# PEER channel mixer of a hybrid decoder step: u tiles of the experts started during top-k, v steps eight steps later, gates built in one fp32 pass and kept in DRAM

**Profile.** How to read it: one execution, slowest core, us unless ns; L and a number is a source line. 1 busy time by engine, 2 the same in 40 slices (tenths; PEclk the granted TensorE clock), 3 DMA queues, 4 the chain that set the end, 5 groups by cost and what they waited for, 6 DMA issues and landing times.

```text
span 2890.3 us, 55547 instructions
## 1 busy us (share of the span) xinstructions
PE 2478.7 (86%) x21845; PEld 2339.2 (81%) x21845; DVE 1940.0 (67%) x2565; ACT 1022.2 (35%) x1156; POOL 473.0 (16%) x220
## 2 busy tenths in 40 slices
PE   6499995788669681269999999999999999999998
PEld 2199995555459681159999999999999999999998
DVE  0467665443186678987877878777787877766666
ACT  1166693111033330133333333333333333333333
POOL 0000001465120000551211212121121211000000
PEclk9699998899679895569999999999999999999999
DMA  9455543588557440015444444444544444445453
GB/s 381 195 182 182 176 172 123 214 322 312 177 204 250 158 145 0 0 59 176 161 161 162 174 162 162 176 161 161 176 159 163 162 174 161 176 175 185 177 176 131
DMA packets 71439, 500.31 MB, mean 173 GB/s; under 512 B 8132, under 2 KB 8396, under 8 KB 14320
## 3 DMA queue, kind: packets, MB, share of 16 engines
q1 hardware_dynamic: 64368, 465.38, 44.4%
q0 software_dynamic: 6912, 32.50, 3.4%
HBM read 483.51 MB, written 14.35 MB: 172 GB/s over the span
## 4 chain that ended last, share of the span: by engine, by line
PE 81%; DVE 10%; DMA 4%; issue 3%; ACT 1%; POOL 1%; DVEq 0%; SPq 0%; ACTq 0%; POOLq 0%
PE ps L391 78%; DVE sb L1102 6%; DMA sb<-in_w_ada 3%; PE ps L429 2%; DVE sb L1108 1%; DVE sb L1105 1%; DMA sb<-rows_dram 0%; DVE sb L1551 0%; DVE sb L1501 0%; DVE sb L1498 0%; POOL sb L1692 0%; DVE sb L1499 0%; ACT sb L854 0%; DVE sb L1497 0%; DVE sb L1500 0%
## 5 line engine op out<-in xcount | busy, mean ns | idle before, releaser
L391 PEld LDWEIGHTS ps<-sb,sb 128*128 128x128 f32 (+1 forms) x20888 | 2298.3, 178 | 370.9 <-issue 245.7
L391 PE MATMUL ps<-sb,sb 128*128 128x264 f32 (+4 forms) x20888 | 2340.9, 273 | 286.2 <-DVE sb L1102 82.0
L1102 DVE TENSOR_TENSOR sb<-sb,sb 128x2048 fp32r<-128x2048 f32 (+12 forms) x1065 | 1360.1, 1312 | 466.0 <-ACT sb L854 320.4
L854 ACT CAST sb<-sb 128x2048 fp32r<-128x2048 f32 x340 | 650.9, 1915 | 536.1 <-PE ps L391 536.1
L1692 POOL TENSOR_TENSOR sb<-sb,sb 128x1056 bf16<-128x1056 bf16 (+3 forms) x157 | 427.7, 2731 | 1281.2 <-DVE sb L1102 1212.7
L1102 DVE TENSOR_TENSOR sb<-sb,ps 128x264 f32<-128x264 f32 (+2 forms) x577 | 253.3, 451 | 125.6 <-PE ps L391 101.2
L1066 ACT ACTIVATE sb<-ps 128x264 f32<-128x264 f32 x128 | 50.1, 391 | 463.9 <-PE ps L391 463.9
L429 PE MATMUL ps<-sb,sb 128*32 128x512 f32 x768 | 118.7, 716 | 33.6 <-DMA sb<-in_w_ada 22.7
L1037 ACT COPY sb<-ps 128x352 f32 x96 | 82.3, 857 | 127.8 <-PE ps L391 127.8
L1102 DVE TENSOR_TENSOR sb<-ps,sb 128x256 f32<-128x256 f32 (+6 forms) x45 | 13.5, 327 | 155.6 <-PE ps L391 149.7
L1108 DVE SCALAR_TENSOR_TENSOR sb<-sb,sb,sb 128x288 f32<-128x288 f32 (+3 forms) x220 | 95.1, 461 | 22.2 <-DMA sb<-v_dram 4.1
(11 more groups left out here) (127 smaller groups left out, 479.5 us busy)
## 6 DMA issues: line engine op xcount, KB each, us to landing
sb<-in_peer_u SPq DMA_DIRECT2D x128, 1024.0 KB, 4.8
sb<-in_peer_v SPq DMA_DIRECT2D x128, 1024.0 KB, 4.9
sb<-in_w_ada SPq DMA_DIRECT2D x96, 1024.0 KB, 7.7
sb<-in_w_in SPq DMA_DIRECT2D x52, 1024.0 KB, 4.8
sb<-in_w_out SPq DMA_DIRECT2D x16, 1024.0 KB, 5.0
sb<-in_w_q SPq DMA_DIRECT2D x16, 1024.0 KB, 4.8
sb<-rows_dram POOLq DMA_DIRECT2D x1, 4096.0 KB, 12.3
sb<-in_state_ssd POOLq DMA_DIRECT2D x8, 512.0 KB, 5.9
```

The lines of the kernel that those rows point to most:

```text
L391: return pe.matmul(out, l, r, start=start, stop=stop)
L854: act.copy(whi[:, slot % 2], wring[:, slot]).then_inc(sem("hi_ready"), 1)
L1102: return dve.tensor_tensor(out, x, y, op)
```

**Timings so far.**

- median of three runs (lowest to highest): 2884.45 us (2882.49 to 2887.56)
- span of the profiled execution: 2890.3 us
- TensorE busy, matmul: 2478.7 us (86%)
- VectorE busy: 1940.0 us (67%)
- ScalarE busy: 1022.2 us (35%)
- GpSimd busy: 473.0 us (16%)
- chain that ended last: TensorE 81%, VectorE 10%, DMA 4%, issue 3%
- 1120 to 1180 us: TensorE / VectorE busy, granted TensorE clock: 8.2 / 55.1 us, 0.50 of full speed
- 1220 to 1260 us: TensorE / VectorE / GpSimd busy, granted clock: 11.5 / 40.0 / 33.8 us, 0.50
- 2400 to 2800 us: TensorE / VectorE busy, granted clock: 400.0 / 267.1 us, 1.00

**Task.**

```python
def one(xb):                                   # PEER, per block of tokens
    qh = (xb @ w_q).reshape(tb, 8, 2, 128)
    s = einsum('thsd,hskd->thsk', qh, sub_keys)
    sv, si = top_k(s, 16)                      # per head and side
    cand = (sv[:, :, 0, :, None] + sv[:, :, 1, None, :]).reshape(tb, 8, 256)
    cv, ci = top_k(cand, 16)
    i1 = take_along_axis(si[:, :, 0], ci // 16, -1)
    i2 = take_along_axis(si[:, :, 1], ci % 16, -1)
    eid = i1 * 128 + i2                        # 16384 experts
    gate = softmax(cv)
    a = einsum('td,thkd->thk', xb, u_tab[eid])
    return einsum('thk,thkd->td', gate * gelu(a), v_tab[eid])
x = x + g2 * peer(modulated_rmsnorm(x))        # then the final rmsnorm
```

**Change tried.** The first 32 u tiles (eight steps) run right after the query tiles, while VectorE does top-k; their GELU goes, not yet gated, into a ring of eight steps in SBUF. GpSimd makes the low parts of the query tiles from the second on and of the first 20 u tiles. The prompt halves come before the sample tokens in top-k. All 128 values of i2 are built in one pass of 24 groups in fp32 (11 fp32 matmuls of 128 columns each instead of four passes of 33 bf16 matmuls of 32), two groups after each of 12 u tiles; ScalarE copies the result into a stage and sends each third group's stage to DRAM. Each step's gates come back by a GpSimd DMA, 528-byte runs, two steps ahead. The v tiles of a step then run eight steps after its u tiles: 24 steps of v and u, and 8 of v alone.

```diff
-TILES = ((TP, TS), (0, P), (P, P))
+TILES = ((0, P), (P, P), (TP, TS))
 GT = 11
 NG = T // GT
-EARLY = 8
-QE = 32
-GDN_STEPS = 12
+NTG = 8
+TG = T // NTG
+LEAD = 8
+NSTEP = 32
+POOL_U = 20
+GATE_U = 18
+GDN_STEPS = 13
...
 
 
-            with sp.Fori(0, N_U // SLOTS) as i:
-                for half, src in enumerate((a["peer_u"], a["peer_v"])):
+            tiles(a["peer_u"], lo_ready, L_E, LEAD * SLOTS)
+            with sp.Fori(0, NSTEP - LEAD) as i:
+                for half, (src, t0) in enumerate(((a["peer_v"], 0), (a["peer_u"], LEAD * SLOTS))):
                     for s in range(SLOTS):
-                        sp.wait_ge(lo_ready, i * (2 * SLOTS) + (L_E + SLOTS * half + s - SLOTS + 1))
-                        sp.dma_start(wring[:, s, :, :], src[i * SLOTS + s]).then_inc(landed[s], 16)
-
-            sp.wait_ge(sem("coef_ready"), N_U + 2)
+                        sp.wait_ge(lo_ready, i * (2 * SLOTS) + (L_E + LEAD * SLOTS + SLOTS * half + s - SLOTS + 1))
+                        sp.dma_start(wring[:, s, :, :], src[i * SLOTS + (t0 + s)]).then_inc(landed[s], 16)
+            tiles(a["peer_v"], lo_ready, L_E + 2 * N_U - LEAD * SLOTS, LEAD * SLOTS, t0=N_U - LEAD * SLOTS)
+
...
+            def u_tile(n, b):
+
+                pe.wait_ge(sem("gelu_done"), n + 1)
+                tile(ps[:, b, 0:T], b, n + L_E, hTh, hTl)
+
...
+            def gate_group(n, b):
+
+                pe.wait_ge(sem("aoh_ready"), n + 1)
+                pe.wait_ge(sem("boh_ready"), n + 1)
+                pe.wait_ge(sem("g_copied"), n + 1)
+                for j in range(GT):
+                    last = mm(ps[:, 2 + 3 * b + j // 4, (j % 4) * P:(j % 4 + 1) * P], Aoh[:, b, j, :], Boh[:, b, j, :])
+                last.then_inc(sem("g_ps"), 1)
+
+            pe.wait_ge(sem("q_ready"), N_Q + SLOTS - 3)
+            u_tile(0, 0)
+            scores(N_Q // SLOTS - 1, 3)
+            pe.wait_ge(sem("q_ready"), N_Q + SLOTS - 2)
...
+            u_pairs(4, 6)
+            turn(0, 2)
+            u_pairs(10, 2)
...
+            u_pairs(12, 4)
+            turn(1, 6)
+            u_pairs(16, 2)
+            pe.wait_ge(sem("top_done"), 3)
...
-            def gate_group(n, b, bank):
-
-                pe.wait_ge(sem("aoh_ready"), n + 1)
-                pe.wait_ge(sem("boh_ready"), n + 1)
-                pe.wait_ge(sem("g_copied"), n + 1)
-                for j in range(GT):
-                    for part in range(3):
-                        last = mm(ps[:, bank + b, j * QE:(j + 1) * QE], Aoh[:, b, j, :], Boh[:, b, j, part, :],
-                                  part == 0, part == 2)
-                last.then_inc(sem("g_ps"), 1)
...
+            with pe.Fori(0, NG // 4) as i:
                 for b in range(2):
-                    gate_group(i * 2 + b, b, 2)
-            turn(2)
-            with pe.Fori(EARLY // 2, NG // 2) as i:
-                for b in range(2):
-                    gate_group(i * 2 + b, b, 2)
-            pe.wait_ge(sem("g_copied"), NG + 2)
-
-            def expert_step(i, gates, g0):
-                for s in range(SLOTS):
-
-                    pe.wait_ge(sem("gelu_done"), i * SLOTS + s + 1)
-                    tile(ps[:, s % 2, 0:T], s % 2, i * (2 * SLOTS) + (L_E + s), hTh, hTl)
-                    if gates and s:
-                        gate_group(g0 + gates[s - 1], gates[s - 1] % 2, 6)
+                    u_tile(i * 2 + (GATE_U + b), b)
+                    for g in range(2):
+                        gate_group(i * 4 + (2 * b + g), g)
+            u_pairs(GATE_U + NG // 2, LEAD * SLOTS - GATE_U - NG // 2)
+
+            def v_step(i, m0, hi, lo):
+
+                pe.wait_ge(sem("coef_ready"), i + 1)
                 for q in range(4):
-
-                    b, m = q % 2, i * (2 * SLOTS) + (L_E + SLOTS + q)
-                    pe.wait_ge(sem("hi_ready"), m + 1)
+                    b = q % 2
...
-            with pe.Fori(0, 12) as i2:
-
-                expert_step(i2 * 2, (0, 1, 2), i2 * 6 + NG)
-                expert_step(i2 * 2 + 1, (3, 4, 5), i2 * 6 + NG)
-            with pe.Fori(24, 32) as i:
-                expert_step(i, None, None)
+            with pe.Fori(0, NSTEP - LEAD) as i:
+                v_step(i, i * (2 * SLOTS) + (L_E + LEAD * SLOTS), chi, clo)
+                for s in range(SLOTS):
+                    pe.wait_ge(sem("gelu_done"), i * SLOTS + (LEAD * SLOTS + s + 1))
+                    tile(ps[:, s % 2, 0:T], s % 2, i * (2 * SLOTS) + (L_E + (LEAD + 1) * SLOTS + s), hTh, hTl)
+            with pe.Fori(0, LEAD // 2) as i:
+                for b, (hi, lo) in enumerate(((chi, clo), (chi2, clo2))):
+                    v_step(i * 2 + (NSTEP - LEAD + b), i * (2 * SLOTS) + (L_E + 2 * N_U - (LEAD - b) * SLOTS), hi, lo)
...
-            def gate_copy(n, b, quarter, t0, bank=6):
-
-                act.wait_ge(sem("g_ps"), n + 3)
-                act.copy(G[:, bass.ds(quarter, QE), bass.ds(t0, GT)].rearrange("p a t -> p t a"),
-                         ps[:, bank + b, 0:GT * QE].rearrange("p (t a) -> p t a", t=GT)).then_inc(sem("g_copied"), 1)
...
+            def lands(m):
+                return (T_U + m) // SLOTS * 16 + 16
+
+            def u_done(j):
+
+                act.wait_ge(gemm_done, T_U + j + 1)
+                act.activation(ring[:, j, :], ps[:, j % 2, 0:T], ACT.Gelu).then_inc(sem("gelu_done"), 1)
+                high((j + 2) % SLOTS, lands(j + 2), None)
+
+            def gate_copy(g):
+
+                tg, t0 = g // 3, g % 3 * GT
+                if tg >= 2 and t0 == 0:
+                    act.wait_ge(sem(f"stage_out{tg % 2}"), 16 * (tg // 2))
+                act.wait_ge(sem("g_ps"), g + 3)
+                act.copy(stage[tg % 2].rearrange("p s t f -> p t s f")[:, t0:t0 + GT],
+                         ps[:, 2 + 3 * (g % 2):5 + 3 * (g % 2), :].rearrange("p a n -> p (a n)")[:, 0:GT * P]
+                         .rearrange("p (t s f) -> p t s f", t=GT, f=SLOTS)).then_inc(sem("g_copied"), 1)
+                if g % 3 == 2:
+                    act.wait_ge(sem("g_copied"), g + 3)
+                    act.dma_start(a["g_dram"][tg], stage[tg % 2]).then_inc(sem(f"stage_out{tg % 2}"), 16)
...
+            def v_tiles(i, at, m0, last=False):
+
+                for q in range(4):
+                    act.wait_ge(sem("v_done"), i * KT + (4 * q + 5))
+                    if not (last and q >= 2):
+                        high((q + 2) % SLOTS, at + lands(m0 + q + 2), None)
+
+            with act.Fori(0, (NSTEP - LEAD) // LEAD) as turns:
+                for r in range(LEAD):
+                    i = turns * LEAD + r
+                    v_tiles(i, i * 32, LEAD * SLOTS)
+                    act.wait_ge(sem("coef_ready"), i + 1)
+                    for s in range(SLOTS):
+                        act.wait_ge(gemm_done, i * SLOTS + (T_U + LEAD * SLOTS + s + 1))
+                        act.activation(ring[:, r * SLOTS + s, :], ps[:, s % 2, 0:T], ACT.Gelu
+                                       ).then_inc(sem("gelu_done"), 1)
+                        high((s + 2) % SLOTS, i * 32 + lands((LEAD + 1) * SLOTS + s + 2), None)
+            for k in range(LEAD):
+                v_tiles(NSTEP - LEAD + k, 0, 2 * N_U - (LEAD - k) * SLOTS, last=k == LEAD - 1)
...
             for j in range(N_Q):
-                low(L_Q + j + 1, (j + 1) % SLOTS)
-                if j >= 2:
-                    keys(j - 2)
-            keys(N_Q - 2)
-            keys(N_Q - 1)
-
-
-            dve.wait_ge(sem("x1_stored"), 16)
+                keys(j)
...
+            prompt(0, sv, siu)
             dve.wait_ge(sem("score_ps"), N_Q + 1 + SLOTS)
             top16([(ps[:, 4, 0:128], sv_s[:, 0, :], siu_s[:, 0, :], work[:, 0:128])])
             link(dve.tensor_copy(sv_s[:, 1, :], siu_s[:, 0, :]))
             dve.sem_inc(sem("pair_ready"), 1)
+            prompt(1, sv_2, siu_2)
...
-            def gate_parts(t0, n, ready):
-
-                dve.wait_ge(sem("tk_ready"), ready)
-                for part in range(3):
-                    link(dve.tensor_copy(gp[:, t0:t0 + n, part], gT[:, t0:t0 + n]))
-                    if part < 2:
-                        link(tt(gT[:, t0:t0 + n], gT[:, t0:t0 + n], gp[:, t0:t0 + n, part], ALU.subtract))
-                dve.sem_inc(sem("gp_ready"), 1)
-
-            def one_hots(n, b, quarter, t0):
-
+            def one_hots(n, b):
+
+                t0 = n * GT
                 dve.wait_ge(sem("g_ps"), n + 1)
-                tt(Soh[:, b], over(iota[:, quarter * QE:(quarter + 1) * QE], GT),
-                   over(i2T[:, bass.ds(t0, GT)], QE, 2), ALU.is_equal).then_inc(sem("soh_ready"), 1)
-                tt(Aoh[:, b], over(iota, GT), over(i1T[:, bass.ds(t0, GT)], P, 2), ALU.is_equal
+                tt(Soh[:, b], over(iota, GT), over(i2T[:, t0:t0 + GT], P, 2), ALU.is_equal
+                   ).then_inc(sem("soh_ready"), 1)
+                tt(Aoh[:, b], over(iota, GT), over(i1T[:, t0:t0 + GT], P, 2), ALU.is_equal
                    ).then_inc(sem("aoh_ready"), 1)
...
```

(267 more changed lines are left out.)

82 lines of the change are left out of this document (27 added, 55 removed).

**After the run.** New time over old: 0.9624, so faster.

The changed kernel takes 2778.95 us (median of four runs, 2772.83 to 2781.97) beside 2885.22 us before: ratio 0.9624, 95% interval 0.9607 to 0.9641. It is 106 us faster; 191 us had been forecast, and the time lies 39 us above the range. The profiled execution took 2781.97 us, its span is 2780.2 us.

The account below looks back on a forecast made before the run. TensorE was taken to bound the expert steps: 1073 + 1499 us of tiles + 51 us of gate matmuls = 2623 us; 55 us of waits made 2678, and with tail and span offset 2693. Predicted: 2694 us, between 2660 and 2740.

Parts of the forecast that it names:

- expert work in the hole: Between last query tile (1073.0 us) and first expert tile (1268.0 us), TensorE does almost nothing for 195 us; 32 u tiles go there.
- the gates leave the expert steps: Expert steps: removing three quarters of the gates takes 51.63 us to 46.84 us, 4.79 us in each of 24, 115 us.
- every tile at 5.86 us: Expert u and v tiles: 256 tiles at 46.84 / 8 = 5.86 us, 1499 us, if TensorE never waits.
- one half-clock figure for the gate matmuls: Gate pass: sixteen fp32 matmuls took 6.23 us at half clock, so 0.195 us each at full clock, 51 us in all.
- 55 us of waits: TensorE's estimated waits: 15 to 20 us until top-k ends, 20 us in the gate pass, 15 us for gates through DRAM.
- the tail: After the last v tile: stays 21 us.
- span to median: Whole kernel: the profiled span lies 6 us above the median.
- v steps that wait for their gates' load and their three products: Strongest way to a slower kernel: some 8 us in 32 v steps, about 2950 us; slower was given 0.04.
- 20 us of waits on the gate pass: Gate pass: VectorE's two one-hots, GpSimd's product and the low parts take turns, some 20 us of TensorE waits.
- 15 to 20 us on top-k: Ahead of the gate pass: TensorE waits some 15 to 20 us until top-k has ended.
- 4.4 us a low part: GpSimd's low parts: about 4.4 us a tile, twice a 1024-column operation of 2.22 us, fitting under a 5.86 us tile.
- The DRAM way: Before the first v step: the gates' way through DRAM costs some 15 us of waits.

**Why the prediction was right in its direction and wrong in its size.**

**What made the kernel faster.** Two things, and the forecast named both. First, expert work in the hole: before, TensorE was busy for only 35 of the 195 us between the query tiles and the first expert tile, while VectorE did top-k and the first quarter of the gates. With the first 18 u tiles put back behind top-k, and all else as changed, the kernel lost 61 us of the 106. Second, the gates leave the expert steps: 24 steps fell from 51.01 us on the mean to 47.00 us, 96 us in all. The forecast had 115 us, since it took one step of 51.63 us for all of them; its time does not rest on that figure, because it adds up tiles. The 96 us are read from the traces and were not undone by themselves. Out of them the gate pass has to be paid (12 periods of 13.04 us with a u tile of 5.83 us in each leave 87 us for all four quarters, while before the first quarter had its place in the hole) and the loss in the last steps below. On the traces this adds up: ahead of the first expert tile TensorE had spent 195 us on other work and waits, and ahead of the first v tile it now spends 322 us less 187 us for the 32 u tiles, which is 60 us less; the steps took 96 us less, the last eight 47 us more: 109 of the 110 us between the two spans.

**Where the other 85 us went.** The sum had every tile at 5.86 us, one half-clock figure for the gate matmuls, 55 us of waits, all ahead of the first v step, and the tail. It comes to 2693 us, and the forecast was put 1 us above it. Against the trace:

| stretch | forecast | measured | miss |
|---|---|---|---|
| last query tile (1073) to the first v tile | 1367 us | 1395.4 us | +29 |
| 24 steps of v and u | 24 x 46.84 = 1124 us | 2525.4 - 1395.4 = 1130 us | +6 |
| last 8 v steps | 32 tiles x 5.86 = 187 us | 2759.4 - 2525.4 = 234 us | +47 |
| span to median | -6 us | -1 us | +5 |

The tail after the last v tile was 21 us, as forecast.

**The failed step: the last 8 v steps.** The forecast took v steps alone at 5.86 us a tile, as if TensorE never waited there. But each step's coefficients are three VectorE products of 1056 columns, 5.3 us in one piece, and in these steps they stood between a low part and the additions that empty PSUM. While u tiles still ran, that lump fell beside a u tile, which needs none of those additions; without u tiles it fell beside a v tile, which does. TensorE stood still for 4.0 to 4.3 us in each of seven steps, 28 us. Over the 6 to 7 us behind each stop its granted clock was 0.52 to 0.76 of 2.4 GHz, which is where the other 18 us or so lie: TensorE was busy for 206.0 us in these steps, and 32 tiles at 5.86 us take 187.5 us. With the three products spread over three tiles there was no stop, the clock stayed at 1.00, and the kernel took 45 us less, 2735 us, which lies inside the forecast's range. As the way to a slower kernel the forecast had named v steps that wait for their gates' load and their three products, 8 us in all 32 steps; its sum has neither for these steps. The load was not it: the gates landed in 4.6 us at the median, two steps ahead. The products held up seven steps.

The page "TensorE: Matmul & The Clock Gate" of the Trainium skill (What's actually happening) has the clock follow how busy TensorE has lately been. The trace agrees: 0.72 and 0.62 behind stops of 4.33 and 4.02 us, 1.00 in the run without stops.

**The second mis-sized term: TensorE's own work ahead of the first v step.** The 29 us of the first row are not waits: the forecast gave them 55 us, and they were 52.6. But from the end of the last query tile (1076 us, 3 us later than before) to the first v tile TensorE was busy for 266.8 us, where 32 tiles at 5.86 us and 51 us for the gate matmuls make 239. The gate pass has most of the difference: it kept TensorE busy for 144.1 us with 13 u tiles and the 24 groups, so 13 tiles at 5.86 us leave 68 us for the groups, 17 more than forecast. The 0.195 us a matmul were half of a row that was taken to be at half clock; the granted clock over that row was 0.59 on the mean, so half was too little. Where TensorE was busy throughout, with GpSimd's product left out, a group took 2.46 us and not 2.15, 7 us more over 24 groups. In the pass as it ran, with stops, the granted clock was 0.96 on the mean, and the groups took 9 us more than that. The rest lies in top-k: its own small matmuls, which the sum had left out, and u tiles at a granted clock of 0.94 on the mean.

**What the waits hide: GpSimd slows VectorE.** The forecast put 20 us of waits on the gate pass because VectorE's one-hots, GpSimd's product and the low parts take turns, and 15 to 20 us on top-k; they were 21 and 20 us. It priced GpSimd's work by itself, 4.4 us a low part (4.9 measured), and gave no working for the waits, so that they came out is in part luck. What it left out is that GpSimd's work makes VectorE's instructions longer. In the gate pass the period of one u tile and two groups was 13.04 us. With GpSimd's product left out it was 10.76 us, TensorE's stops in the pass were gone, the same one-hots fell from 2.27 to 1.69 us and the same low parts from 3.92 to 2.29 us, and the kernel took 30 us less; how much of that is the longer instructions and how much the product's place in the chain was not separated. In top-k a product of two operands took 3.89 us on the mean beside GpSimd's low parts and 2.29 us without them, and top-k ended 49 us later; VectorE was busy for 122 of 135 us there, and for 81 of 86 us without them, so some 41 of the 49 us are longer instructions. Still, filling the hole paid, since the 18 tiles brought 105 us of work into it. The DRAM way was sized well: TensorE's wait for the first coefficients was 11.3 us, against some 15 us.

The page "SBUF — State Buffer" of the Trainium skill (Who interferes with whom) says that a VectorE instruction with two SBUF inputs contends with a GpSimd instruction that reads SBUF, that copies and casts can be shut out for a whole GpSimd instruction, and that a reduction is not touched. The trace agrees in all three: 3.89 against 2.29 us, a cast that began just behind a GpSimd instruction and ended with it (4.55 against 0.23 us), and 2.29 us either way.

**What to carry to other kernels.**

When a pipeline changes its mix of work, price its last steps by themselves: what hid beside the stage that has ended (here 5.3 us of VectorE beside u tiles) can stand in the way of the one that is left. Cut such a lump to pieces that fit each tile's slack before asking for faster transfers. Work moved to GpSimd is not free for VectorE: take the durations of VectorE's two-operand and cast instructions from a stretch in which GpSimd is busy. Before a row is scaled from one clock to the other, read the granted clock of that very row; and where steps differ, take the mean of many, not one.

**What the hardware showed that was not expected.**

- A VectorE cast of 128 columns, 0.23 us alone, took 2.38 us on the mean next to GpSimd instructions of 4.9 us; VectorE's long reductions next to them lost nothing (2.29 us). Short instructions in a chain lose the most by their own length. The means mix two cases: of the eight products of two operands in top-k, the three that began while a GpSimd instruction ran took 6.5 to 6.6 us, and the five that began ahead of one or beside none took 2.29 us.
- A stop of TensorE of 4 us cost about 6.7 us: a v step with one took 30.1 us ((2716.07 - 2535.59) / 6), where four tiles at 5.86 us take 23.4 us, since the granted clock was 0.52 to 0.76 over the 6 to 7 us behind it.
